# Gate rows from spread columns, the gate in the last output-weight rows, six row buffers and the sample's sums amid its last jobs

### What does this kernel compute?

```python
def adaln_params(cvec, w_mod_l, b_mod_l):
    m = jnp.einsum('...d,de->...e', jax.nn.silu(cvec), w_mod_l) + b_mod_l
    shift, scale, gate = jnp.split(m, 3, axis=-1)
    return shift, scale, gate

sh, sc, gt = adaln_params(c, w_mod[l], b_mod[l])          # c_ctx for the prompts
h = rmsnorm(xs, norm_gain[l]) * (1.0 + sc[:, None, :]) + sh[:, None, :]
gq, gk, gv, g_f, g_b, dq, dk, dv, gate = project(h, w_in[l], w_gla_alpha[l], b_gla_alpha[l])
o_gla, _, _ = gla_bidirectional(gq, gk, gv, g_f, g_b, state_gla_fwd[:, l], state_gla_bwd[:, l])
o_diff = diff_attention(dq, k_all, v_all, lam)
xs = xs + gt[:, None, :] * merge_heads(o_gla, o_diff, gate, gla_head_gain[l], diff_head_gain[l], lam_init, w_out[l])
y_sample = rmsnorm(xs, final_gain)
```

### What does the change do?

The gate rows are now computed on all 128 partitions: the two conditioning columns are spread over 128 columns each (`csb`), and each of four `gr` items, one behind each of the first four remaining attention jobs, multiplies them with a block of `w_mod`; VectorE adds the bias and writes `gt_bc`. The two-row product, its fp32 broadcast through TensorE (`gb`) and the copies on ScalarE are gone. The output rows have six buffers in the place of the projection weights, and the input rows are loaded straight into them once the last `gr` is done. The sample's two output projections, over seven eighths of the contraction, stand between its last three attention jobs, with their gate product and the addition of the input rows. For the last eighth the gate is multiplied into the last 128 rows of `w_out` (`w8g`), so `oq` needs one addition on VectorE. For the last head norm and the sample's final norms the root is Ln and Exp on ScalarE instead of two operations on GpSimd. The final scaling and the store of the sample's tiles go by halves. The heads' transposes `ot` of the sample come one job earlier.

```diff
--- before.py
+++ after.py
@@ -148,18 +148,21 @@
     o += spread(main, side, 1)
-    o += [("mr", 4), ("mr", 5)] + [("gb", i, nb) for i in range(2) for nb in range(2)]
     ends = post(0, 1) + [[("op", 0)], [("op", 1)], [("fs", 0)], [("fs", 1)], [("fn", 0)], [("fn", 1)]]
     ends += post(2, 1) + [[("op", 2)], [("op", 3)], [("fs", 2)], [("fs", 3)], [("fn", 2)], [("fn", 3)]]
     rest = steps[9:]
+    for n, i_nb in enumerate(((0, 0), (1, 0), (0, 1), (1, 1))):
+        rest[n].append(("gr",) + i_nb)
     for h in range(3):
         n = 6 * h + 6
         rest[n] = rest[n] + [("hs", "s", h)]
         rest[n + 1] = rest[n + 1] + [("hp", "s", h)]
-        rest[n + 3] = rest[n + 3] + [("ot", "s", h)]
-    o += spread(rest, ends)
-    o += [("op", 4), ("op", 5), ("hs", "s", 3), ("hp", "s", 3), ("ot", "s", 3)]
+        rest[n + 2] = rest[n + 2] + [("ot", "s", h)]
+    o += spread(rest[:21], ends)
+    o += rest[21] + [("op", 4)] + rest[22] + [("op", 5)] + rest[23]
+    o += [("hs", "s", 3), ("hp", "s", 3), ("ot", "s", 3)]
     o += [("oq", 4), ("oq", 5), ("fs", 4), ("fs", 5), ("fn", 4), ("fn", 5)]
     return o
...
@@ -371,8 +371,8 @@
         z4 = zone(24 * 1024)
         wbuf = [z4.take([128, 8, 512], BF16) for _ in range(3)]
-        t = again(z4, 16 * 1024)
-        xn = [t.take([128, D], F32) for _ in range(2)]
+        t = again(z4)
+        xn = [t.take([128, D], F32) for _ in range(6)]
         z5 = zone(33 * 1024)
         gqT = z5.take([128, 2, 768], BF16)
...
@@ -387,11 +387,12 @@
         E = [t.take([128, 2, 512], BF16) for _ in range(4)]
         t = again(z5, 9 * 1024)
         od2 = t.take([128, 2, 4, 128], F32)
-        xt = [t.take([128, D], F32) for _ in range(2)]
+        yt = [t.take([128, D], F32) for _ in range(2)]
         t = again(z5, 21 * 1024)
         junk2 = [t.take([128, 512], F32) for _ in range(2)]
         ogb = [t.take([128, 512], BF16) for _ in range(2)]
         t1 = t.take([128, 2, 2, 128], F32)
+        w8 = t.take([128, D], F32)
         z6 = zone(11 * 1024)
         wAB = z6.take([128, 8, 544], BF16)
...
@@ -545,13 +562,14 @@
                         P.wait_ge(sem("sqD" if kc >= 6 else "sqA"), b + 1 if kc >= 6 else 2 * b + kc // 4 + 1)
                         ins = mm(psb(it), onesb, sqb[b % 2][:, kc, :], kc == 0, kc == 7)
                     ins.then_inc(MM[it][0], 1)
-                elif k == "mr":
-                    nb = it[1]
-                    P.wait_ge(sem("cs"), 1)
-                    wb, s, v = wslot(("mod", nb))
+                elif k == "gr":
+                    _, i, nb = it
+                    P.wait_ge(sem("csb"), 2)
+                    wb, s, v = wslot(("mod", 4 + nb))
                     P.wait_ge(s, v)
                     for kc in range(8):
-                        ins = mm(psb(it)[0:2, :], cs[:, kc, :], wb[:, kc, :], kc == 0, kc == 7)
+                        ins = mm(psb(it), csb[:, i, kc, :], wb[:, kc, :], kc == 0, kc == 7)
                     ins.then_inc(MM[it][0], 1)
                 elif k == "md":
@@ -598,11 +616,6 @@
                     nt = 256 if kind == "q" else 512
                     P.wait_ge(sem("rxA"), n)
                     mm(psb(it)[:, 0:nt], constb[:, C_R:C_R + 128], rx[(n - 1) % 4][:, 0:nt], True, True).then_inc(MM[it][0], 1)
-                elif k == "gb":
-                    _, i, nb = it
-                    P.wait_ge(sem("selr"), 1)
-                    P.wait_ge(*EV[("mr", 5)])
-                    mm(psb(it), selr[:, i, :], mrow_g[0:2, nb * 512:(nb + 1) * 512], True, True).then_inc(MM[it][0], 1)
                 elif k == "gz":
                     u = it[1]
                     P.wait_ge(sem("d_wal"), 32)
@@ -772,14 +785,15 @@
                             if T >= 4 and mc >= 4:
                                 P.wait_ge(*EV[("ot", "s", mc - 4)])
                             o_ = oT0[T][:, mc, :] if mc < 4 else oT1[:, T, mc - 4, :]
-                            ins = mm(psb(it, nb), o_, woutb[:, mc, nb * 512:(nb + 1) * 512], mc == 0, mc == 7)
-                        if T < 4:
-                            ins.then_inc(sem("op_done"), 1)
+                            ins = mm(psb(it, nb), o_, woutb[:, mc, nb * 512:(nb + 1) * 512], mc == 0, mc == (7 if T < 4 else 6))
+                        ins.then_inc(sem("op_done"), 1)
                 elif k == "oq":
                     T = it[1]
                     P.wait_ge(*EV[("ot", "s", 3)])
+                    P.wait_ge(sem("w8g"), 1)
                     for nb in range(2):
-                        mm(psb(("op", T), nb), oT1[:, T, 3, :], woutb[:, 7, nb * 512:(nb + 1) * 512], False, True).then_inc(sem("op_done"), 1)
+                        mm(psb(it, nb), oT1[:, T, 3, :], w8g[:, nb * 512:(nb + 1) * 512], True, True).then_inc(sem("oq_done"), 1)
         def act():
...
@@ -918,6 +928,15 @@
                         A.wait_ge(sem("od"), NTH[("ap", T // 2, 3)])
                         ins = a.activation(out=junk2[i], in_=od[T // 2][:, T % 2].rearrange("p h v -> p (h v)"), func=AF.Square, scale=128.0 ** -0.5)
                     ins.then_inc(sem("hsq"), 1)
+                elif k == "hp" and PNO[it[1:]] == len(POSTS) - 1:
+                    n = PNO[it[1:]]
+                    i = n % 2
+                    A.wait_ge(sem("red"), n + 1)
+                    A.wait_ge(*EV[("hp",) + POSTS[n - 2]])
+                    w = A.step(a.activation(out=lnr[:, 0:2], in_=ssq[i][:, 0:2], func=AF.Ln, bias=epsb, scale=1.0))
+                    A.wait_ge(A.own, w)
+                    a.activation(out=rsh[i][:, 0:2], in_=lnr[:, 0:2], func=AF.Exp, scale=-0.5).then_inc(sem("rshA"), 1)
                 elif k == "ot":
                     _, T, half = it
                     pv = psb(it).rearrange("p (h t) -> p h t", h=4)
...
                     if NTH[it] > 2:
-                        A.wait_ge(sem("frs"), NTH[it] - 2)
-                    a.activation(out=junk3, in_=xn[T % 2], func=AF.Square, scale=D ** -0.5, accum_out=fss[T % 2]).then_inc(sem("fsq"), 1)
+                        row_root_done(A, NTH[it] - 2)
+                    a.activation(out=junk3, in_=xn[T], func=AF.Square, scale=D ** -0.5, accum_out=fss[T % 2]).then_inc(sem("fsq"), 1)
+                    if T >= 4:
+                        A.wait_ge(sem("fsq"), NTH[it])
+                        A.wait_ge(sem("yn"), NTH[it] - 2)
+                        w = A.step(a.activation(out=lnf[T % 2], in_=fss[T % 2], func=AF.Ln, bias=epsb, scale=1.0))
+                        A.wait_ge(A.own, w)
+                        a.activation(out=frs[T % 2], in_=lnf[T % 2], func=AF.Exp, scale=-0.5).then_inc(sem("frsA"), 1)
         def dve():
...
@@ -969,12 +1000,15 @@
                     V.wait_ge(sem("sqA"), 2 * b + 2)
                     for kc in range(8):
                         v.tensor_tensor(out=xu[b][:, kc, :], in0=xu[b][:, kc, :], in1=rstd[b % 2], op=ALU.mult).then_inc(sem("xn"), 1)
-                elif k == "mr":
-                    nb = it[1]
-                    sl_ = slice((nb - 4) * 512, (nb - 3) * 512)
-                    sums_done(V)
+                elif k == "gr":
+                    _, i, nb = it
+                    sl_ = slice(nb * 512, (nb + 1) * 512)
                     V.wait_ge(sem("d_bmod"), 16)
-                    v.tensor_tensor(out=mrow_g[:, sl_], in0=psb(it)[0:2, :], in1=bmod_g[:, sl_], op=ALU.add).then_inc(EV[it][0], 1)
+                    v.tensor_tensor(out=gt_bc[i][:, sl_], in0=psb(it), in1=bmod_g[:, sl_], op=ALU.add).then_inc(EV[it][0], 1)
+                    if it == last("gr"):
+                        V.wait_ge(*EV[it])
+                        V.wait_ge(sem("d_w8"), 16)
+                        v.tensor_tensor(out=w8g, in0=w8, in1=gt_bc[1], op=ALU.mult).then_inc(sem("w8g"), 1)
                 elif k == "mt":
                     V.wait_ge(*MM[("md", 3)])
                     V.wait_ge(sem("d_small"), 48)
...
@@ -1161,13 +1190,16 @@
                     if p_ == 2:
                         V.wait_ge(*EV[it])
                         v.tensor_tensor(out=sxb[p_], in0=sx[p_], in1=by(SECOND_MID), op=ALU.mult).then_inc(sem("sxb"), 1)
+                        sums_done(V)
+                        for i in range(2):
+                            v.tensor_copy(out=csb[:, i], in_=cs[:, :, i:i + 1].to_broadcast([128, 8, 128])).then_inc(sem("csb"), 1)
                 elif k == "hs":
                     _, T, half = it
                     n = PNO[(T, half)]
                     i = n % 2
                     V.wait_ge(sem("hsq"), n + 1)
...
@@ -1216,28 +1248,37 @@
                     V.wait_ge(*EV[it])
                     v.scalar_tensor_tensor(out=od[ci][:, :, h, :], in0=t1[:, :, 1], scalar=nlam, in1=t1[:, :, 0], op0=ALU.mult,
                                            op1=ALU.add).then_inc(sem("od"), 1)
-                elif k == "oq" or k == "op" and it[1] < 4:
+                elif k == "op":
                     T = it[1]
                     n = ONO[T]
                     ii = 0 if T < 4 else 1
```

(105 more changed lines are left out.)

15 lines of the change are left out of this document (4 added, 11 removed).

### What did one profiled run look like?

One profiled execution on the slowest core, in us unless ns is written; L12 is line 12 of the kernel. 1 busy time (PEld: TensorE's weight loads), 2 busy tenths in 40 slices (PEclk: granted clock), 3 DMA queues, 4 the chain that ended last, 5 costly groups with the idle time before them and its releaser, 6 DMA issues.

```text
span 303.2 us, 5005 instructions; the slowest of 8 cores (297.1 to 303.2 us)
## 1 busy us (share of the span) xinstructions
PE 222.1 (73%) x1613; PEld 113.1 (37%) x1613; DVE 163.7 (54%) x314; ACT 133.5 (44%) x221; POOL 88.5 (29%) x112
## 2 busy tenths in 40 slices
PE   0006015499778999899994999989988999679820
PEld 0003012176324555354552445444533455345400
DVE  0010505954157523574999868664885166666563
ACT  0035024733337126546672245363753764973421
POOL 8700000000000041333577535541744130431312
PEclk9999555799959999999999899999999599999985
DMA  6999999999960035810091084492934932501403
GB/s 144 212 162 156 198 241 162 140 157 224 223 167 8 0 47 94 129 47 37 35 189 21 36 127 143 63 126 57 238 54 59 165 55 71 210 3 69 183 28 138
DMA packets 27838, 35.00 MB, mean 115 GB/s; under 512 B 4831, under 2 KB 21410, under 8 KB 27812
## 3 DMA queue, kind: packets, MB, share of 16 engines
q0 software_dynamic: 20032, 17.33, 41.0%
q1 hardware_dynamic: 7780, 17.34, 18.4%
HBM read 46.22 MB, written 5.77 MB: 171 GB/s over the span
## 4 chain that ended last, share of the span: by engine, by line
PE 41%; DMA 23%; DVE 14%; issue 7%; ACT 6%; another core or an unknown queue 4%; POOL 3%; DVEq 0%; SPq 0%; ACTq 0%; POOLq 0%
PE psb L518 39%; DMA arena<-wmod 15%; DMA arena<-xT 6%; DMA arena<-s 2%; DVE arena L1197 2%; PE psb L761 2%; POOL arena L1312 1%; DVE arena L971 1%; ACT arena L817 1%; DVE arena L1235 1%; DVE arena L1121 1%; DVE arena L1230 1%; ACT arena L939 1%; POOL arena L1257 1%
## 5 line engine op out<-in xcount | busy, mean ns | idle before, releaser
L518 PE MATMUL psb<-arena 128*128 128x512 bf16 (+8 forms) x1357 | 205.9, 308 | 65.1 <-ACT arena L801 27.2
L518 PEld LDWEIGHTS psb<-arena 128*128 128x128 bf16 (+3 forms) x1357 | 98.4, 100 | 166.3 <-issue 98.2
L939 ACT ACTIVATE arena<-psb 128x1024 bf16<-128x1024 f32 x32 | 32.3, 1035 | 12.6 <-PE psb L518 12.6
L1253 POOL DMA_DIRECT2D arena<-win x6 | 5.4, 910 | 98.8 <-PE psb L518 98.8
L761 PE MATMUL psb<-arena 128*128 128x129 bf16 x256 | 20.8, 226 | 4.0 <-ACT arena L939 3.0
L971 DVE TENSOR_TENSOR arena<-arena 128x512 f32<-128x512 f32 x24 | 14.7, 684 | 16.5 <-ACT arena L810 16.4
L965 DVE TENSOR_TENSOR arena<-arena 128x1024 bf16<-128x1024 f32 x3 | 3.7, 1226 | 32.5 <-DMA arena<-xT 32.5
L1286 POOL TENSOR_TENSOR arena<-arena 128x512 bf16<-128x512 f32 (+1 forms) x12 | 14.2, 1198 | 23.4 <-DVE arena L1081 23.4
L1302 POOL TENSOR_TENSOR arena<-arena 128x512 f32<-128x512 f32 x12 | 16.9, 1413 | 13.9 <-DVE arena L1095 13.9
L761 PEld LDWEIGHTS psb<-arena 128*128 128x128 bf16 x256 | 15.3, 100 | 11.3 <-issue 11.3
L801 ACT ACTIVATE arena<-arena 128x2048 bf16<-128x2048 f32 (+1 forms) x6 | 8.8, 1479 | 20.2 <-DMA arena<-xT 20.2
(11 more groups left out here) (104 smaller groups left out, 217.7 us busy)
## 6 DMA issues: line engine op xcount, KB each, us to landing
arena<-win POOLq DMA_DIRECT2D x7, 1024.0 KB, 46.9
arena<-xT SPq DMA_DIRECT2D x6, 1024.0 KB, 13.3
arena<-wmod POOLq DMA_DIRECT2D x6, 1024.0 KB, 22.0
arena<-xtm SPq DMA_DIRECT2D x6, 512.0 KB, 3.4
arena<-wout POOLq DMA_DIRECT2D x2, 1024.0 KB, 14.0
yp<-arena SPq DMA_DIRECT2D x4, 512.0 KB, 3.0
ndk<-arena SPq DMA_DIRECT2D x4, 256.0 KB, 2.0
ndv<-arena SPq DMA_DIRECT2D x4, 256.0 KB, 3.6
```

Of the source, the lines that this page charges most:

```text
L518: return nc.tensor.matmul(out, lhsT=lhsT, rhs=rhs, start=start, stop=stop)
L939: a.activation(out=E[n % 4], in_=psb2(it), func=AF.Exp, scale=SCALE_ATT).then_inc(EV[it][0], 1)
```

### What were the times without the change?

| | us |
|---|---|
| time, median of 3 (lowest to highest) | 305.49 (304.23 to 306.3) |
| the profiled execution: its own time | 304.33 |
| the profiled execution: span of the slowest core (5) | 303.2 |
| spans of the eight cores | 297.1 to 303.2 |
| TensorE busy | 222.1 (73%) |
| VectorE busy | 163.7 (54%) |
| ScalarE busy | 133.5 (44%) |
| GpSimd busy | 88.5 (29%) |
| first `av` group behind the gate rows, 238.38 us | 1.05 |
| an `av` group at the full granted clock, 242.30 us | 0.63 |
| last `av` group: start, time | 282.17, 0.61 |

### What was expected?

Bound by TensorE with short waits, then at the end by a serial chain over VectorE, ScalarE and GpSimd. Terms -4 + 2.5 + 4.7 - 4 = -0.8, called -2: 303.5 us, range 299.5 to 308.

### Faster or slower?

Slower: a run takes 3.5% more time than it did.

The changed kernel took 315.84 us (median; 315.5 to 317.19), the kernel before 305.49 us. The ratio is 1.0353, with a 95% interval of 1.0295 to 1.041; it is taken over the fast executions alone, those in which neither die lagged behind the other at a lower clock, and so is not quite the ratio of the two medians. The profiled execution took 317.19 us; its slowest core is core 1, with a span of 316.1 us, and the other cores took 305.6 to 313.8 us.

The account below looks back on a forecast made before the run.

Parts of the forecast that it names:

- The output weights: At the first output projection: row loads delay weights about 4 us, TensorE waits 2 to 4 us, taken as 2.5.
- The even share: Row loads and output weights in flight together share the DMA engines evenly, so the weights land about 4 us later.
- its rival: Row loads take most of the DMA engines, weights land at 250 us or later: 309 us; slower given 0.20.
- The sample's projections ahead of the last attention group: Two projections, 6.21 us, moved before the last attention group push it back, less some 1.5 us of filled waits: +4.7.
- The tail: From last attention group to the end: additions leave, roots on ScalarE, scaling and store by halves; 20.4 to 16.4 us, -4.0.
- The gate rows: TensorE from 228.1 us: 10.3 us of gate rows and products become about 7.1 us of matmuls; gain about 4.
- The last step of the sum: Whole kernel: from the summed -0.8 to -2 us, because some more idle time may be filled.

### Why the forecast of a small gain was wrong

The main cause of the outcome: the change added two losses to the last third, which together cost more than twice what the rest of the change gained. One is TensorE's wait for the output weights, which share the DMA engines with six row loads: with nothing but these loads held back until the weights had landed, the ratio to the kernel before fell from 1.0353 to 1.0141, 6.5 us. The other is the late order: with it alone put back to that of before, the ratio fell to 1.0066, 8.8 us; with both, to 0.9823, or 299.82 us. The parts of the forecast one by one:

**The order, and what was not in the sum at all.** The forecast said nothing of packing the prompts' norms, transposes and projections into 21 steps instead of 24, nor of the sample's transposes one step earlier; this term stood at nothing without a reason. In the changed kernel TensorE waits 4.11 us and then 2.37 us for a head norm; in the kernel before no such wait was over 1.2 us. The norm is a chain through ScalarE, VectorE and GpSimd (4.6 us on the slowest core, from the sample's squares at 266.11 us to its transposes at 270.75 us), and with fewer attention steps between its links nothing covers it. With the rows held back in each case, putting the sample's two projections back gave a ratio of 1.001, and putting side work and transposes back as well 0.9823: 5.7 us for these two. Moving only the transposes back didn't help (1.0114 against 1.0141, within the intervals), and a prompt's transposes then waited 5.16 us. From that 1.0114 to 0.9823 it is 8.9 us, of which the projections are 4.0 us (below); about 5 us are left for the packing, an estimate that takes the parts to add up. The packing alone was not run. The half clock of the matmuls behind such a wait adds to it: eight 128x128 products took 1.12 us behind the 4.11 us wait and 0.71 us in the kernel before.

**The output weights.** The forecast saw this contention, and mis-sized it: it took 2.5 us of waiting, from weights that land about 4 us late if the two kinds share evenly. Measured were 9.0 to 11.2 us on five cores and 3.9 to 4.7 us on three, median 9.2. The step that failed is the time at which the weights land.

TensorE came to the first projection when it was expected (15.0 us after the issue of the weights on the slowest core; 14.3 by the forecast), and the rows were issued when they were expected (10.4 us after it; 10 by the forecast). The forecast took the 14.0 us of the profile's page for the time until the weights are in, but that figure is the mean of two transfers. The later one landed 16.3 us after its own issue, 17.3 us after the first, at 245.9 us and not at 243, and the first projection of the kernel before started only 1 us behind that. So not 4 us of transfer were left when the row loads came, but 6.5 us (median of the cores in the kernel with the rows held back, 5.6 to 8.3), and TensorE would have had to wait without any row loads: 1.2 to 3.9 us with the rows held back.

The even share itself fits the measured median: the weights came in 23.8 us after their issue instead of 16.9, so the 6.5 us that were left took 13.4. With the right landing time the forecast's own rule gives about that. It was not the same on every core: on three the weights took 18.4 to 19.4 us, on five 23.4 to 26.0. The DMA share was 1.07 in the window before the rows came and 1.0 to 1.2 in all windows until 247 us, so the 3 MB of rows came out of the weights' share. The forecast had this course as its rival (weights that land at 250 us or later, 21 us after their issue, and a time of 309 us); five cores did so, and the rest of the loss came from the order.

The Trainium skill, "DMA: Bandwidth & Descriptors", section "Queues, rings and completion order", says that each DMA engine takes turns between the queues that have work for it, a packet at a time. By that rule a second queue slows the first for as long as both have work, whoever was first. The trace agrees: the later half of the weights took 25.0 us on the slowest core instead of 16.3, although the rows were issued last.

The idle time also cost clock. On the slowest core the granted clock was 0.50 (1.2 GHz) from 239 to 251 us, and the 36 matmuls behind took 9.98 us, 0.277 us each, where 28 of the same shape took 6.21 us, 0.222 us each, in the kernel before: 2.0 us more for the 36.

**The sample's projections ahead of the last attention group.** The forecast gave +4.7 us for the move and, in the tail, credited the additions that leave it. This term held. With only these two projections put back (loads held back in both) the stretch up to the end of the last attention group was 5.0 us shorter and the tail 1.7 us longer (medians of the cores), and the kernel was 4.0 us faster. Moving 6.4 us of TensorE's work out of a stretch where it had to wait 5.99 us anyway is a loss, and the tail's gain didn't pay for it.

**The tail.** Forecast -4.0 us, from 20.4 to 16.4; measured 16.8 (median of the cores), -3.6. The size was right, the links only in part. The roots on ScalarE took 0.30 and 0.20 us, but only one of the two additions left the tail: the other ran from 299.81 to 301.04 us, behind the last attention group and ahead of the last head's work on VectorE. And the gain came with the new order: with the order of before, and the same roots and halves, the tail took 20.6 us, no less than the 20.4 us before.

**The gate rows.** Forecast -4 us. From the first gate-row matmul to the end of the fourth attention group behind it, it was 14.8 us before (228.1 to 242.9) and 10.6 us after (221.7 to 232.3), so the size was right. It bought little: TensorE came earlier to the first projection, where the weights were not in yet. Even with the row loads held back it waited 1.2 to 3.9 us there. In the kernel with both causes undone, the stretch from the issue of the output weights to the end of the last attention group took 54.6 us, against 54.7 us before, so the 4.2 us were lost again within it. That kernel is 1.8% faster than before, and the earlier load below is worth 1.8% by itself. The gate rows were not measured alone.

**The start.** The forecast passed over one line: the third block of x waits for the small first weights instead of the first large block. With it put back the ratio rose from 1.0353 to 1.0533, 5.5 us. On core 1 of each kernel the last x loads were issued by 56.0 instead of 62.2 us, and TensorE's idle time between 70 and 80 us, 2.4 us, was gone. Without this gain the change cost 5.3%.

**The last step of the sum.** The forecast went from -0.8 to -2 us with idle time that might be filled. No row stood behind it, and TensorE's idle time grew instead, from 81 to 92 us on the slowest core.

### What carries over to other kernels?

Before moving a load earlier, or to a moment of its own, look at what is in flight then and who waits for it first: a later, larger transfer on another queue stretches the one that matters, and can be held back by one wait on the first one's semaphore (here no engine then waited for the rows). Take the landing of the last transfer, not a median over transfers. When side work is packed into fewer steps of a main loop, count the chain that hangs between two of its items (here the norm's squares, sum, root and scaling, 4.6 us) against the work that the steps between give. Work that fills a stretch where its engine must wait anyway is free; moved in front of the last main job, 6.4 us of it made that stretch 5.0 us longer and the tail only 1.7 us shorter.

### What did the runs show of the hardware?

The same program on eight cores gave very different waits: 3.9 to 4.7 us on three cores and 9.0 to 11.2 us on the other five, though all issue the same transfers within 2.6 us of each other. With the order of before, it was 2.5 to 3.2 us on four cores and 9.6 to 10.9 us on four. The split goes by neighbouring cores, 0 and 1, 2 and 3, 4 and 5, 6 and 7. In each of these four pairs, in all eight profiled kernels, the core that issued its output weights later (by its own clock, which starts with its first instruction) also got them in the longer time. In the changed kernel, cores 6 and 7 issued them at 219.63 and 220.10 us and had them after 19.4 and 25.1 us; cores 4 and 5, which issued them within 0.15 us of each other, after 23.4 and 24.2 us. What the two cores of a pair share, and why the later one loses, no run here shows.

Ln and Exp for a root ran without a table load between them. The one load that they need, 1.28 us, was put by a dummy Ln behind the last Exp of the attention, where ScalarE had no other work (it stood idle for 8.02 us afterwards):

```profile
293.09 1.28 ACT L961 ACT_TABLE_LOAD   x1
...
303.69 0.30 ACT L937 ACTIVATE arena<-arena 128x2 f32<-128x2 f32 x1 [0.67 <-DVE arena L1204]
304.08 0.20 ACT L939 ACTIVATE arena<-arena 128x2 f32<-128x2 f32 x1
```
